# Recurrent heads of a two-layer block on one core: output slabs summed in PSUM, convolution from PSUM during the output pass

### Which function is being tuned?

```python
def mlstm_chunkwise(q, k, v, i_pre, f_pre):
    ...
    qk = jnp.einsum('bhctd,bhcsd->bhcts', qc, kc) * dmat
    num = (jnp.einsum('bhcts,bhcsv->bhctv', qk, vc)
           + inter_w[..., None] * jnp.einsum('bhctd,bhcdv->bhctv', qc, C_prev))
    den = jnp.sum(qk, axis=-1) + inter_w * jnp.einsum('bhctd,bhcd->bhct', qc, n_prev)
    h = num / jnp.maximum(jnp.abs(den), jnp.exp(-m_t))[..., None]
    ...

def even_mixer(h, layer, w_in, ...):
    p = jnp.einsum('bsd,de->bse', h, w_in)
    da_q, da_k, da_v, da_z, ml_qk, ml_v, ml_i, ml_f, ml_o, ml_z = _split(p, EVEN_SIZES)
    ...
    qk = jax.nn.silu(causal_dwconv(ml_qk, conv_w, conv_b))      # 4 taps
    ml_q, ml_k = _split(qk, (ML_HEADS * ML_QK_DIM, ML_HEADS * ML_QK_DIM))
    hm = mlstm_chunkwise(...)
    hm = hm * jax.nn.sigmoid(ml_o).reshape(B, S, ML_HEADS, ML_V_DIM)
    hm = rmsnorm(hm, ml_head_g)
    y_b = hm.reshape(B, S, ML_WIDTH) * jax.nn.silu(ml_z)
    y = jnp.concatenate([y_a, y_b], axis=-1)
    return jnp.einsum('bse,ed->bsd', y, w_out)
```

### What was edited?

In each of the first three recurrent heads the two output slabs are summed in PSUM in one pass (`ml_out`), one in an ordinary slot and one in slot C; VectorE adds each sum once, and between the additions makes the eight convolution steps of the next head from PSUM, not from a padded copy in SBUF. The values of a head are projected after that pass, and each half of them is turned and copied as soon as it is there. One quarter of the z-gate projection moves into the chunk loop, whose quarters start two chunks earlier. The last head is normalised, turned and multiplied by halves of the tokens, the first half normalised on ScalarE. The scaling of q goes into other operations. The core of the diff:

```diff
@@ SyncE, GpSimd: order of slabs (SyncE shown)
+            def load_head(h, last=False):
+                n, row = IN_ML + 8 * h + 2, IN_ML + 10 * h + 2
+                for s in range(3):
+                    load_in(n + s, s % 2, row + s)
+                load_c(C_ML + 2 * h, w_in, row + 5)
...
@@ TensorE
             def ml_head(h, last=False):
-                pe.wait_ge(m_x.sem, m_x.at(h, 0))
-                project(IN_ML + 10 * h + 2, 0)
-                pe.wait_ge(m_x.sem, m_x.at(h, 1))
...
-                project(IN_ML + 10 * h + 3, 1, between=turn_keys)
+                pe.wait_ge(m_conv.sem, m_conv.at(h, 3))
+                project(n, 0, between=turn_keys)
                 pe.wait_ge(m_qkl.sem, m_qkl.at(h, 1))
...
-                pe.wait_ge(m_vt.sem, m_vt.at(h, 0))
-                turn_tiles(PS[0], lambda b: mt[:, b * P:(b + 1) * P], m_vtr.sem)
-                pe.wait_ge(m_vt.sem, m_vt.at(h, 1))
-                turn_tiles(PS[1], lambda b: kt[:, b * P:(b + 1) * P], m_vtr.sem)
+                pe.wait_ge(m_conv.sem, m_conv.at(h, 7))
+                project(n + 1, 1, between=lambda: turn_values(0))
+                pe.wait_ge(m_vl.sem, m_vl.at(h, 3))
+                project_quarter(n + 2, 0, 0)
+                turn_values(1)
+                project_quarter(n + 2, 0, 1)
...
-                    project_quarter(IN_ML + 10 * h + (4 + c // 4), c // 4, c % 4)
-                pe.wait_ge(m_ot.sem, m_ot.at(h, 0))
-                project(IN_ML + 10 * h + 6, 0)
+                    if c < NC - 2:
+                        project_quarter(n + 2 + (c + 2) // 4, (c + 2) // 4, (c + 2) % 4)
+                    if c == NC - 2:
+                        pe.wait_ge(m_ot.sem, m_ot.at(h, 0))
+                        project_quarter(n + 4, 0, 0)
+                for part in range(1, 4):
+                    project_quarter(n + 4, 0, part)
...
-                for e in range(0 if last else 2):
-                    pe.wait_ge(m_yl.sem, m_yl.at(h, e))
-                    if e == 0:
-                        pe.wait_ge(m_y.sem, m_y.at(h, 1))
-                    project_out_in(IN_ML + 10 * h + (10 + e), OUT_ML + 2 * h + e, my_hi[e], my_lo[e], e)
+            def ml_out(h, passes, out0, last=False):
+                pe.wait_ge(m_yl.sem, m_yl.at(h))
+                pe.wait_ge(in_split.sem, in_split.at(out0))
+                pe.wait_ge(c_split.sem, c_split.at(C_ML + 2 * h + 1))
+                slabs = [(1, my_hi[0], my_lo[0]), (C, my_hi[1], my_lo[1])]
+                for e in range(2):
+                    if last and e == 1:
+                        pe.wait_ge(m_yl.sem, m_yl.at(h, 3))
+                    out_pass(OUT_ML + 2 * h, e, e * KT, slabs, False, passes[e], last=(e == 1), ends=(in_mm, c_mm))
@@ ScalarE, last head
+                    for c in range(NC // 2):
+                        act.activation(hm[:, c, :], hm[:, c, :], ACT.Copy, scale=stat[:, c:c + 1]).then_inc(m_na.sem, 1)
@@ VectorE
+            def conv_step(h, which, j):
+                dst, x = (mt, kt)[which], PS[which]
+                col = lambda tap: par[:, bass.ds(h + (COL["conv_w"] + 8 * tap + 4 * which), 1)]
+                if j == 0:
+                    dve.tensor_scalar(dst[:], x, col(CONV - 1), par[:, bass.ds(h + (COL["conv_b"] + 4 * which), 1)],
+                                      ALU.mult, ALU.add).then_inc(m_conv.sem, 1)
+                else:
+                    dve.wait_ge(m_conv.sem, m_conv.at(h, 4 * which + j - 1))
+                    dve.scalar_tensor_tensor(dst[:, j:T], x[:, 0:T - j], col(CONV - 1 - j), dst[:, j:T], ALU.mult, ALU.add)\
+                       .then_inc(m_conv.sem, 1)
...
+                    for t in range(2 * KT):
+                        add_tile(OUT_ML + 2 * h, t // KT, t, False, C_ML + 2 * h + 1 if t == 2 * KT - 1 else None, done=c_mm)
+                        if t in CONV_AFTER:
+                            conv_step(h + 1, *divmod(CONV_AFTER.index(t), CONV))
+            CONV_AFTER = (0, 2, 4, 6, 8, 10, 12, 14)
```

More of the change, by code:

```diff
@@ L69 @@
 N_C_DRAM = C_SG + SG_TILES - 2
+C_ML = C_SG
+TC_SG = C_SG + 2 * ML_HEADS
+T_SV, T_SG, T_SG_OUT, T_END = (n - 2 * ML_HEADS for n in (IN_SV, IN_SG, IN_SG_OUT, N_IN))
 OUT_DA = F_TILES
@@ L424, in _ @@
             load_c(C_SG - 1, w_c, C_SG - 1)
+            def load_head(h, last=False):
[3 more added lines that the diff above has]
+                load_c(C_ML + 2 * h, w_in, row + 5)
+                for s in range(3, 5):
+                    load_in(n + s, s % 2, row + s)
+                if not last:
+                    for s in range(5, 7):
+                        load_in(n + s, s % 2, row + (s + 1))
+                load_c(C_ML + 2 * h + 1, w_in, row + (7 if last else 9))
+                load_in(n + (5 if last else 7), 1, row + (6 if last else 8))
@@ L425, in _ @@
             with sp.Fori(0, ML_HEADS - 1) as h:
[L426 to L429, removed]
+                load_head(h)
+            load_head(ML_HEADS - 1, last=True)
             with sp.Fori(0, SG_TILES // 2) as j:
                 for s in range(2):
-                    load_in(IN_SV + 2 * j + s, s)
-            load_in(IN_SG, 0)
-            load_in(IN_SG + 1, 1)
+                    load_in(T_SV + 2 * j + s, s, IN_SV + 2 * j + s)
@@ L444, in _ @@
-            load_in(IN_SG_OUT - 2, 0)
-            load_c(C_SG + 2 * SG_TILES - 3, gv_scr, SG_TILES - 1)
+                load_in(T_SG + 2 * d, 0, IN_SG + 2 * d)
+                load_c(TC_SG + 2 * d - 1, gv_scr, d)
+                load_in(T_SG + 2 * d + 1, 1, IN_SG + 2 * d + 1)
+                load_c(TC_SG + 2 * d, w_c, C_SG + d - 1)
+            load_in(T_SG_OUT - 2, 0, IN_SG_OUT - 2)
+            load_c(TC_SG + 2 * SG_TILES - 3, gv_scr, SG_TILES - 1)
             for s in range(1, 4):
-                load_in(IN_SG_OUT - 2 + s, s % 2)
+                load_in(T_SG_OUT - 2 + s, s % 2, IN_SG_OUT - 2 + s)
@@ L559, in causal_decays, with split_slab, split_head @@
                 pool.tensor_tensor(dt3, dt3, causal[:].unsqueeze(1).to_broadcast([P, NC, P]), ALU.mult).then_inc(m_mask.sem, 1)
-            with pool.Fori(0, ML_HEADS - 1) as h:
[L562 to L569, removed]
+            def split_slab(h, s):
+                split_in(IN_ML + 8 * h + (2 + s), s % 2, 4 * h + (IN_ML + 2 + s) // 2)
+            def split_head(h, last=False):
+                for s in range(2):
+                    split_slab(h, s)
+                causal_decays(h)
+                split_slab(h, 2)
+                split_c(C_ML + 2 * h)
+                for s in range(3, 6 if last else 7):
+                    split_slab(h, s)
+                split_c(C_ML + 2 * h + 1)
+                if not last:
+                    split_slab(h, 7)
+            with pool.Fori(0, ML_HEADS - 1) as h:
+                split_head(h)
+            split_head(ML_HEADS - 1, last=True)
+            pool.wait_ge(m_yl.sem, m_yl.at(ML_HEADS - 1, 3))
+            split_in(T_SV, 0, T_SV // 2)
             residual(0, range(1, KT, 2))
-            for s in range(2):
-                split_in(IN_SV + s, s, IN_SV // 2)
+            split_in(T_SV + 1, 1, T_SV // 2)
             for k in range(1, KT, 2):
@@ L736, in spread_rstd, with out_pass @@
                 spread(norm, e, rstd_q[e]).then_inc(n_rstd_wide.sem, 1)
-            def out_pass(o, e, t0, slabs, late, between, last=False):
+            def out_pass(o, e, t0, slabs, late, between, last=False, ends=None):
                 for d in range(KT):
@@ L748, in out_pass @@
                                    n == 0, n == len(slabs) - 1)
+                        if last and d == KT - 1 and ends is not None:
+                            mm.then_inc(ends[n].sem, 1)
                     if last and d == KT - 1:
-                        mm.then_inc(in_mm.sem, 2)
+                        if ends is None:
+                            mm.then_inc(in_mm.sem, 2)
                     else:
@@ L1175, in ml_head @@
                 if last:
-                    turn_outputs()
+                    pe.wait_ge(m_z.sem, m_z.at(h, 0))
+                    for t in range(2):
+                        if t == 0:
+                            pe.wait_ge(m_na.sem, m_na.at(0))
+                        else:
+                            pe.wait_ge(m_n.sem, m_n.at(h))
+                            pe.wait_ge(m_z.sem, m_z.at(h, 1))
+                        turn_tiles(PS[t], lambda b: hm[:, 4 * t + b % 4, b // 4 * P:(b // 4 + 1) * P], m_ntr.sem)
                 else:
@@ L1179, in ml_head @@
                         pe.wait_ge(m_z.sem, m_z.at(h, e))
-                        project(IN_ML + 10 * h + (8 + e), e, between=None if e else turn_outputs)
-                for e in range(0 if last else 2):
-                    pe.wait_ge(m_yl.sem, m_yl.at(h, e))
-                    if e == 0:
-                        pe.wait_ge(m_y.sem, m_y.at(h, 1))
-                    project_out_in(IN_ML + 10 * h + (10 + e), OUT_ML + 2 * h + e, my_hi[e], my_lo[e], e)
```

(154 more changed lines are left out.)

103 lines of the change are left out of this document (50 added, 53 removed).

### What did one profiled run look like?

One profiled execution on the slowest core, in us unless ns is written; L12 is line 12 of the kernel. 1 busy time (PEld: TensorE's weight loads), 2 busy tenths in 40 slices (PEclk: granted clock), 3 DMA queues, 4 the chain that ended last, 5 costly groups with the idle time before them and its releaser, 6 DMA issues.

```text
span 3074.4 us, 38842 instructions
## 1 busy us (share of the span) xinstructions
PE 2864.0 (93%) x14522; PEld 2285.2 (74%) x14522; DVE 1453.5 (47%) x2224; ACT 774.6 (25%) x1383; POOL 1212.1 (39%) x573
## 2 busy tenths in 40 slices
PE   5899999999988899999978998898879999999997
PEld 2578888888866677777756787787658878888885
DVE  7433343343374555565555574737350134444445
ACT  3420000000043333333331322222333331211212
POOL 0254444444343322222221333423254356566554
PEclk9999999999999999999998999999889999999999
DMA  9111111111111001011001111111222211111113
GB/s 370 63 55 48 48 48 48 48 48 48 41 49 69 22 29 33 27 34 34 27 28 28 34 50 41 55 34 48 83 96 89 89 69 69 55 55 68 55 62 117
DMA packets 58223, 185.27 MB, mean 60 GB/s; under 512 B 17300, under 2 KB 17428, under 8 KB 55976
## 3 DMA queue, kind: packets, MB, share of 16 engines
q1 hardware_dynamic: 37152, 152.68, 14.6%
q10 hardware_dynamic: 21000, 31.61, 2.9%
HBM read 163.22 MB, written 21.05 MB: 60 GB/s over the span
## 4 chain that ended last, share of the span: by engine, by line
PE 78%; DVE 11%; issue 4%; ACT 4%; POOL 1%; DMA 1%; DVEq 0%; ACTq 0%; POOLq 0%; SPq 0%
PE ps L624 24%; PE ps L626 23%; PE ps L625 23%; PE ps L954 2%; PE ps L761 1%; PE ps L692 1%; PE ps L965 1%; DVE acc L1932 1%; DVE tree L1814 1%; DVE stat L2081 1%; PE ps L812 1%; DVE da_p L2092 1%; DVE ml_t L2216 1%; DVE da_al L2101 1%; ACT ps L1590 1%
## 5 line engine op out<-in xcount | busy, mean ns | idle before, releaser
L484 POOL TENSOR_TENSOR slab_hi<-slab_raw,zero 128x1024 fp32r<-128x1024 f32 x227 | 442.4, 1949 | 1525.7 <-PE ps L626 1434.4
L624 PE MATMUL ps<-h_hi,slab_hi 128*128 128x512 f32 x2512 | 1001.6, 399 | 25.5 <-DVE h_lo L1895 10.9
L625 PE MATMUL ps<-h_lo,slab_hi 128*128 128x512 f32 x2512 | 988.1, 393 | 0.0
L626 PE MATMUL ps<-h_hi,slab_lo 128*128 128x512 f32 x2512 | 988.1, 393 | 0.0
L486 POOL TENSOR_TENSOR slab_lo<-slab_raw,slab_hi 128x1024 fp32r<-128x1024 f32 x227 | 574.2, 2530 | 17.8
L624 PEld LDWEIGHTS ps<-h_hi,slab_hi 128*128 128x128 f32 x2512 | 478.1, 190 | 137.2 <-issue 21.7
L626 PEld LDWEIGHTS ps<-h_hi,slab_lo 128*128 128x128 f32 x2512 | 477.0, 190 | 102.5
L625 PEld LDWEIGHTS ps<-h_lo,slab_hi 128*128 128x128 f32 x2512 | 478.4, 190 | 95.4
L1932 DVE TENSOR_TENSOR acc<-ps,acc 128x512 f32<-128x512 f32 x448 | 294.9, 686 | 57.5 <-PE ps L626 55.1
L1939 DVE TENSOR_TENSOR ffn_p<-ps,ffn_g 128x1024 f32<-128x1024 f32 x22 | 27.0, 1225 | 456.3 <-PE ps L626 449.1
L1930 DVE SCALAR_TENSOR_TENSOR resid<-ps,mod,resid 128x512 f32<-128x512 f32 x320 | 212.8, 742 | 0.0
(11 more groups left out here) (315 smaller groups left out, 3847.1 us busy)
## 6 DMA issues: line engine op xcount, KB each, us to landing
slab_raw<-w_in SPq DMA_DIRECT2D x168, 512.0 KB, 3.5
mod_big<-mod_w SPq DMA_DIRECT2D x12, 2048.0 KB, 12.9
slab_raw<-w_c SPq DMA_DIRECT2D x43, 512.0 KB, 3.5
res_scr<-resid ACTq DMA_DIRECT2D x4, 2048.0 KB, 7.6
resid<-res_scr ACTq DMA_DIRECT2D x2, 4096.0 KB, 12.9
gv_scr<-sg_t ACTq DMA_DIRECT2D x16, 512.0 KB, 2.6
slab_raw<-gv_scr SPq DMA_DIRECT2D x16, 512.0 KB, 3.5
resid<-x_t SPq DMA_DIRECT2D x2, 2048.0 KB, 16.8
```

The source lines that it names most:

```text
L484: pool.tensor_tensor(hi, raw[slot][:], zeros, ALU.add).then_inc(hi_done.sem, 1)
L624: pe.matmul(dst, w_h, r_h, start=first, stop=False, skip_group_check=True)
L625: pe.matmul(dst, w_h, r_l, start=False, stop=False, skip_group_check=True)
L626: return pe.matmul(dst, w_l, r_h, start=False, stop=last, skip_group_check=True)
```

### How fast was the old version?

| | |
|---|---|
| median of 3 runs | 3077.92 us |
| profiled execution | 3076.16 us, span 3074.4 us |
| TensorE matmul busy | 2864.0 us (93%), 14522 instructions |
| VectorE busy | 1453.5 us (47%) |
| GpSimd busy | 1212.1 us (39%) |
| ScalarE busy | 774.6 us (25%) |
| chain that ended last | PE 78%, DVE 11%, issue 4%, ACT 4% |
| mean granted TensorE clock | 0.97 |

### What happened to the run time?

The kernel now needs 1.8% less time.

After the change the median is 3023.57 us (4 runs, 3017.42 to 3023.76), before it 3077.3 us in the same rounds (4 runs, 3075.4 to 3078.0). The ratio is 0.9822, with a 95% interval of 0.9805 to 0.9839. That is faster by 53.7 us. The profiled execution after took 3023.49 us, with a span of 3021.7 us against 3074.4 us.

What follows compares the result with a forecast made beforehand. TensorE was taken to set the time of the four recurrent heads; 35 us between heads, 5 in the first and 9 in the last sum to 49 us, giving 3029 us, range 3012 to 3050.

Steps and rivals of the forecast that it cites:

- between heads: Three gaps of 12.8 us, ahead of the chunk loop, should close to about 1 us each: 35 us gained.
- The price of the gap: Ahead of the chunk loop, TensorE loses 8.3 us idle and 4.5 us to slow work, about 12.8 us a head.
- what closes the gap: An output pass (22 us) between q/k projection and dependent work, with convolution from PSUM and halved additions, closes three gaps: 35 us.
- The first head: TensorE idles 5.5 of 139 us there and the key convolution still follows the adds: 5 us gained.
- The lag of VectorE: Output pass: 21 us of VectorE work in 22.5; some us of lag, paid at key transposes, lowers gain to 30 us or so.
- The step of 3.18 us: One convolution step measured at 3.18 us, against about 1.28 us assumed for each of eight in the output pass.
- The strongest way to the other side: VectorE lags in every output pass, four PSUM banks fill, TensorE stops and slows in three heads: 3090 us; slower 0.03.
- The last head: Token halves take most of 5.99 us normalisation and half the transposes off the path; one gate quarter sits earlier: 9 us.

### Why was the prediction right in its total, and where it was not?

**The main cause.** The kernel became 53.7 us faster mainly because TensorE, which sets the time of the four recurrent heads, no longer stops and slows ahead of each chunk loop. A period of one head fell from 139.95 to 127.44 us with the same 629 matmuls: TensorE's idle time in it fell from 8.3 to 0.5 us, and its granted clock rose from 0.95 to 1.00. Three periods make 37.5 us. The first head gave 5.4 us and the end of the last head 11.7 us.

**The sum.** It was forecast as 35 us between heads, 5 in the first and 9 in the last, 49 us, and a time of 3029 us in a range of 3012 to 3050; measured were 37.5, 5.4 and 11.7, and 3023.57 us. The price of the gap was right: 8.3 us idle and an estimate of 4.5 us for slow work, where TensorE's busy time in a period fell by 4.7 us. The gap was said to keep 1 us and kept 0.5. That the total came out so well although one of the pieces that it hangs on was not counted is in part luck.

**The step that failed: what closes the gap.** The prediction gave the gain between heads to the new order, the convolution in the output pass, with the halved additions only in support. It named the wait for the copies of the values, but did not count at all what closes it: the values are turned in two parts with quarters of projections between. With both of these undone and the order kept (with the convolution from PSUM and the fused operations), a period took 137.05 us, so the order without them brings 2.9 of 12.5 us. With the values late alone, a period took 133.2 us (5.7 more): TensorE again waited 2.4 us for the low part of the turned values, and then ran slow. With the slabs apart alone it took 132.3 us (4.9 more). And with all but the overlap of the convolution it took 136.4 us (9.0 more). These losses add up to 19.6 us, more than the 12.5 us that there were: the pieces need each other. The output pass can hide the convolution only where VectorE has time in it, and the time won shows only where the copies of the values are covered too. What reading the convolution from PSUM, the fused operations and the moved gate quarter are worth in a period, each by itself, was not tried.

**The first head.** Its 5 us were drawn from the 5.5 us in which TensorE idles there, and 5.4 came. With the values late alone the first head took 101.0 us, against 96.1 after the change and 101.5 before: 4.9 of the 5.4 us come from the piece that was not counted. The size was right by luck.

**The lag of VectorE.** The prediction feared that 16 additions and eight convolution steps, 21 us in a pass of 22.5 us, would lag and cost some us. They did not: VectorE still waits 0.3 us for TensorE in every 2.80 us. The step of 3.18 us that it named read the copy in SBUF and began while GpSimd split a slab, as did one of 3.17 us in each of two other heads. After the change the steps read PSUM, and the longest of the 24 that accumulate took 1.28 us. One of these began in the last 0.3 us of a split, and an addition from PSUM ran inside one (0.68 us, as usual): neither was lengthened. The fear is borne out one step on: with 32 additions VectorE has no pause, and TensorE waits.

**The strongest way to the other side**, that VectorE fills the four PSUM banks and stops TensorE, came only with the slabs apart, and there cost 4.9 us a head. Waits of at most 0.6 us left the mean clock of the period at 1.00.

**The last head.** The 9 us were laid to the token halves and a gate quarter that now sits earlier. With the head whole, its end takes 72.7 us: 65.8 with halves, 77.5 before. So by the traces the halves are worth 6.9 us; the medians differ by 3.7 us, in runs that spread by 4.7 and 6.3. The other 4.8 us were not in the sum: 2.6 come from the multiplication by gain and gate in one operation, between the transposes and the first output matmul, and some 2.3 lie behind that matmul. There 1.0 us is a shorter stretch of slow matmuls, and 1.1 us one VectorE addition that took 1.70 us during a split of GpSimd and takes 0.60 us now that this split stands earlier. The gate quarter shows no gain ahead of the transposes: from z gate to transposes it is 17.9 us before and 18.0 us with the head whole.

The halves also take the normalisation away from a collision. In the whole form one of eight pieces on VectorE took 2.50 us, the others 0.35, with a split of GpSimd (1.97 us) in the midst; in halves, four pieces go to ScalarE (1.71 us) and one of 1.23 us stays on VectorE, which began 0.9 us ahead of the split. The Trainium skill, "SBUF — State Buffer", section "SBUF: two separate sides", says that VectorE and GpSimd share a pair of ports as an exclusive lock: among the operations that use the pair, the one that starts first holds it for the whole instruction, and the other is blocked. This trace agrees, with one piece longer by 2.15 us, about the length of the split.

**Clock.** Ahead of the chunk loop before, 16 transposes took 3.69 us after an idle time of 5.7 us, and 1.76 us after the change without one. With the values late, matmuls of 512 columns started 0.43 us apart after the wait and 0.23 before it. The Trainium skill, "TensorE: Matmul & The Clock Gate", section "What's actually happening", knows two levels of the clock, 1.2 and 2.4 GHz; a factor of 1.9 in the spacing agrees with that.

### What carries over to other kernels?

When an engine that sets the time idles at one place in a loop, list every wait at that place: the second one (here 2.4 us for copies) becomes the whole gap once the first is closed, and the clock falls for it too. Price the room of the helper in the stretch that is to hide its work, additions and all; halving the additions by summing in PSUM was what made the convolution fit. A piece that is worth little alone can be the one without which the others show little, so undo pieces one by one and also together before giving the gain to one of them.

### What did the runs show of the hardware that was not expected?

Additions from PSUM that follow one another directly took 2.47 us for four, 0.6 us each, though a single one is recorded with 0.69 us; a sum over recorded durations overstates a busy VectorE.

Idle time in small pieces left TensorE's clock alone: six waits of at most 0.6 us, 3.2 us in all, went with a mean clock of 1.00, and one wait of 2.4 us with 0.97 in one kernel. In another, with the same wait of 2.4 us and the six small ones besides, the mean was 0.99, and its period is 1 us shorter than the sum of the two losses. That microsecond lies around the slow stretch: from the transposes of the values to the end of the next quarter of a projection it took 11.1 us, against 12.1 us in the first. Why the clock came back sooner there stays open.
